# The two token halves of a projection in two runs, one PSUM bank after the other, in a four-layer hybrid trunk

## The edit

The loop over the two token halves (q, one PSUM bank each) moves from the inside to the outside. A projection of n blocks now runs all its 3n matmuls into the first bank and then all 3n into the second; 24 and 24 for eight blocks. Before, the halves took turns from one matmul to the next. The waits ahead of single blocks stand in the first run alone. Number, operands and results of the matmuls are the same, and the semaphore still counts up with the very last one.

```diff
             n = len(x)
-            for k in range(n):
-                if k in before:
-                    pe.wait_ge(*before[k])
-                for p, (w, v) in enumerate(((0, 0), (0, 1), (1, 0))):
-                    for q in range(2):
+            for q in range(2):
+                for k in range(n):
+                    if k in before and q == 0:
+                        pe.wait_ge(*before[k])
+                    for p, (w, v) in enumerate(((0, 0), (0, 1), (1, 0))):
                         mm = pe.matmul(out[:, q], wr[:, slot, w, b0 + k], x[k][v][:, q * HALF:(q + 1) * HALF],
                                        start=start and k == 0 and p == 0, stop=stop and k == n - 1 and p == 2)
             if inc is not None:
```

## The program it belongs to

```python
for i in range(DEPTH):
    a = rms_norm(h, norm_mix_g[i])
    y = mixer_i(a, ...)                  # mla, hgrn2, s5, retention
    h = h + y
    f = conv_glu_ffn(rms_norm(h, norm_ffn_g[i]), ffn_w_up[i], ffn_conv_w[i], ffn_conv_b[i], ffn_w_down[i])
    h = h + f
return h[:, N_META:]

def conv_glu_ffn(a, w_up, conv_w, conv_b, w_down):
    u = a @ w_up                         # 1024 -> 5632
    u = causal_depthwise_conv(u, conv_w) + conv_b      # width 3
    gate, val = split(u)
    return (silu(gate) * val) @ w_down   # 2816 -> 1024
```

## Where the time went without the edit

| | |
|---|---|
| time, median of 3 runs | 3506.8 us (3504.56 to 3507.42) |
| span of the profiled execution | 3502.8 us |
| TensorE matmul busy | 3042.4 us (87%), 24344 instructions |
| TensorE weight loads busy | 2847.5 us (81%), 24344 instructions |
| VectorE busy | 2287.8 us (65%) |
| GpSimd busy | 1537.3 us (44%) |
| ScalarE busy | 935.4 us (27%) |
| matmuls of `project` (L224), x from `xs` | 13056, 1659.5 us |
| matmuls of `project` (L224), x from `hid` | 6528, 803.4 us |
| chain that ended last | PE 46%, of it L224 36%; DVE 36%; issue 13% |

### Its profile

One profiled execution on the slowest core, in us unless ns is written; L12 is line 12 of the kernel. 1 busy time (PEld: TensorE's weight loads), 2 busy tenths in 40 slices (PEclk: granted clock), 3 DMA queues, 4 the chain that ended last, 5 costly groups with the idle time before them and its releaser, 6 DMA issues.

```text
span 3502.8 us, 62449 instructions
## 1 busy us (share of the span) xinstructions
PE 3042.4 (87%) x24344; PEld 2847.5 (81%) x24344; DVE 2287.8 (65%) x3035; ACT 935.4 (27%) x1276; POOL 1537.3 (44%) x670
## 2 busy tenths in 40 slices
PE   5788899999788799989454469999999999989999
PEld 5555599999788699989444469999998988789999
DVE  5566568861677758881699975888144345478850
ACT  3122233332433233332100113333221221122221
POOL 4111055565222155555445435555643332356663
PEclk9789899999899899999677779999999999999999
DMA  3001022233111122223100002222332222112232
GB/s 110 25 27 33 19 79 84 86 107 98 60 54 48 36 73 84 84 85 103 54 1 0 0 15 89 78 87 87 112 103 77 82 67 73 55 56 89 84 104 83
DMA packets 66509, 235.52 MB, mean 67 GB/s; under 512 B 8144, under 2 KB 9040, under 8 KB 65616
## 3 DMA queue, kind: packets, MB, share of 16 engines
q1 hardware_dynamic: 63648, 225.77, 21.3%
q10 hardware_dynamic: 2736, 7.94, 0.7%
HBM read 231.58 MB, written 2.10 MB: 67 GB/s over the span
## 4 chain that ended last, share of the span: by engine, by line
PE 46%; DVE 36%; issue 13%; DVEq 2%; ACT 1%; POOL 1%; DMA 0%; ACTq 0%; POOLq 0%
PE ps L224 36%; DVE scr L426 7%; DVE scr L423 6%; DVE ub L417 4%; DVE scr L420 3%; PE ps L237 2%; DVE work L1550 2%; PE ps L245 1%; PE ps L1810 1%; DVEq L420 1%; DVE work L1046 1%; PE ps L990 1%; DVE spare L1546 1%; DVE work L792 1%; DVE scr L1538 1%
## 5 line engine op out<-in xcount | busy, mean ns | idle before, releaser
L224 PE MATMUL ps<-xs,wr 128*128 128x264 f32 x13056 | 1659.5, 288 | 71.3 <-POOL xs L336 31.6
L224 PEld LDWEIGHTS ps<-xs,wr 128*128 128x128 f32 x13056 | 1623.0, 192 | 105.0 <-issue 61.5
L212 POOL TENSOR_TENSOR wr<-raw,wr 128x1024 fp32r<-128x1024 f32 x422 | 1103.5, 2617 | 1291.0 <-ACT wr L204 1288.2
L224 PE MATMUL ps<-hid,wr 128*128 128x264 f32 x6528 | 803.4, 286 | 28.2 <-POOL wr L212 13.8
L224 PEld LDWEIGHTS ps<-hid,wr 128*128 128x128 f32 x6528 | 799.0, 190 | 32.3 <-POOL wr L212 15.6
L204 ACT ACTIVATE wr<-raw 128x1024 fp32r<-128x1024 f32 x422 | 442.1, 1050 | 442.2 <-PE ps L224 438.6
L426 DVE SCALAR_TENSOR_TENSOR scr<-ub,convp,scr 128x528 f32<-128x528 f32 x176 | 469.2, 2666 | 24.0 <-DVE scr L423 0.6
L443 DVE TENSOR_TENSOR h<-ps,h 128x528 f32 x32 | 22.7, 708 | 358.1 <-PE ps L224 357.7
L487 POOL TENSOR_TENSOR hid<-scr,hid 128x528 f32 x88 | 137.3, 1561 | 222.8 <-ACT hid L459 222.8
L423 DVE SCALAR_TENSOR_TENSOR scr<-ub,convp,scr 128x528 f32<-128x528 f32 x176 | 205.2, 1166 | 26.6 <-DVE scr L420 17.4
L1363 PE MATMUL ps<-spare,work 128*128 128x256 f32 (+1 forms) x288 | 83.5, 460 | 131.5 <-ACT spare L1618 131.2
(11 more groups left out here) (265 smaller groups left out, 2643.2 us busy)
## 6 DMA issues: line engine op xcount, KB each, us to landing
raw<-in_stream SPq DMA_DIRECT2D x422, 512.0 KB, 3.6
work<-in_ret_tab ACTq DMA_DIRECT2D x4, 1056.0 KB, 5.5
h<-in_h SPq DMA_DIRECT2D x8, 264.0 KB, 5.8
out<-h SPq DMA_DIRECT2D x8, 256.0 KB, 4.6
work<-in_s_b ACTq DMA_DIRECT2D x1, 1024.0 KB, 5.1
work<-in_s_c ACTq DMA_DIRECT2D x1, 1024.0 KB, 6.8
convp<-in_convp ACTq DMA_DIRECT2D x4, 88.0 KB, 1.9
work<-in_mla_tab ACTq DMA_DIRECT2D x1, 264.0 KB, 2.6
```

The costliest lines, as they stand in the source:

```text
L212: pool.tensor_tensor(wr[:, s, 1].rearrange("p a b -> p (a b)"), raw[:, s, :], wr[:, s, 0].rearrange("p a b -> p (a b)").bitcast(F32), ALU. ...
L224: mm = pe.matmul(out[:, q], wr[:, slot, w, b0 + k], x[k][v][:, q * HALF:(q + 1) * HALF], start=start and k == 0 and p == 0, stop=stop and ...
```

## Forecast, written ahead of the run

TensorE's waits inside projections were taken to lie on the path: first tiles 7.5 + 5 us and output projections 3 us, about 15 us slower. Predicted 3520 us, range 3506 to 3533; faster 0.12, same 0.23, slower 0.65.

## On the chip

Run time went up by 0.68%.

The changed kernel takes 3531.4 us (median of four runs, 3525.74 to 3532.08) against 3507.11 us before (four runs); the ratio is 1.0068 with a 95% interval of 1.0055 to 1.0080. That is 24 us slower, on the side and inside the range that were forecast, 1.6 us from its upper end. The two profiled executions differ by a little more, 3530.3 - 3502.8 = 27.5 us of span.

The account below looks back on a forecast made before the run.

Parts of the forecast that it names:

- The waits of a first tile: First tiles of stages: three end 2.5 us later where TensorE already waited, four lose 1.0 to 1.5 us by new waits.
- That all of this lies on the path: Norm sums queue behind the first tile, then VectorE's chain and the spread: its delays, 7.5 + 5 us, delay the kernel.
- The other projections with a wait inside: Output projections with inner waits: S5 once, up to 2.5 us, last retention head 1.5 us; 3 us in the sum.
- That a projection without inner waits does not change: Inside projections without inner waits: matmuls and weight loads stay as many, so no change is expected.
- The other side of the forecast: Half the bank-changing price saved in some 10,000 matmuls on the chain: 55 us gained, near 3467 us; faster had chance 0.12.

## Review

### Why the prediction was right, and where its sum was off

The forecast was some 15 us slower, 3520 us in a range of 3506 to 3533. The change is slower because of where the waits stand, and to a lesser part because the same matmuls go on at a slightly slower pace. With the two runs (all matmuls of one token half, then all of the other) only in projections that have a wait inside, the kernel lost 18.9 us outside the MLA stage behind its first tile, where the granted clock wanders from kernel to kernel; with the two runs only in all the others it lost 9.4 us there; the whole change lost 27.1 us there. (By time the whole change is 24 us slower, 3531.4 against 3507.11 us, and the two parts are 17.4 and 19.6 us; in the profiled execution of the second, 8.3 us lie in that MLA stage, which holds the same matmuls in the whole change and loses 0.1 us there.)

*The waits of a first tile.* A stage begins with a projection of one tile, 48 matmuls, whose eight x blocks are still being made; each has its own wait. The step: 21 matmuls instead of 42 are done when the last x block is needed, so 21 x 0.121 = 2.5 us are lost where TensorE waited for it already, and 1.0 to 1.5 us where it did not. It was right in its mechanism: the four first tiles that had no wait became 1.1, 1.7, 1.2 and 1.7 us longer, with 21 matmuls, a new wait and 27 matmuls in the timeline. The three that waited already were mis-sized, at 3.4, 4.0 and 4.1 us instead of 2.5. In the third feed-forward block the wait grew from 1.78 to 4.23 us, and the 27 matmuls behind it ran at a granted clock of 0.66 and took 5.08 us, where the first block's 27 took 3.54 us at 1.00. That is 1.5 us in this tile: 2.5 + 1.5 = 4.0. In the MLA stage and the fourth feed-forward block, the other two that waited already, the 27 took 5.14 and 5.82 us; there the six matmuls behind the wait had been slow before too, 1.69 us in place of 1.00 (the trace has no granted clock for the first 50 us, so in MLA it is read from these lengths). Moving work from ahead of a wait to behind it costs that work's time, and the clock on top where the matmuls behind the wait run at the lower level. In all, the first tiles lost 17.2 us, where 12.5 were forecast.

*That all of this lies on the path.* The step took every delay of a first tile for a delay of the kernel. This held in part; the HGRN and S5 stages up to their outputs and the four up projections came out 4.1 us shorter in all. In HGRN the first tile's delay had slack. Behind the first tile come the matmuls that sum the squares for the norm, and on them waits VectorE's chain of small operations (from L260). In HGRN VectorE starts this chain only after it has worked on a parameter block (from L1019), and the load of that block ended behind the start of the sums, at 878.22 us against 875.65 before and at 884.78 against 884.01 after:

```profile
878.22 0.50 DVE L1019 MEMSET work<- 128x528 f32 x1 [3.81 <-DMA scr<-in_hgrn_par]
...
884.40 0.30 DVE L260 TENSOR_SCALAR ub<-ps 128x132 f32<-128x132 f32 x1
```

```profile
884.78 0.50 DVE L1019 MEMSET work<- 128x528 f32 x1 [3.73 <-DMA scr<-in_hgrn_par]
...
891.01 0.29 DVE L260 TENSOR_SCALAR ub<-ps 128x132 f32<-128x132 f32 x1
```

The sums moved by 884.01 - 875.65 = 8.4 us, but the chain by 6.6 us, which is what the stage had lost when it began (6.7 us). In the third feed-forward block another 1.1 us came back, because the norm chain now began after GpSimd's weight split instead of under it (before, then after):

```profile
2179.20 2.40 POOL L212 TENSOR_TENSOR wr<-raw,wr 128x1024 fp32r<-128x1024 f32 x1 [1.60 <-ACT wr L204]
2179.41 2.27 DVE L269 CAST ub<-ub 128x132 f32<-128x132 int32 x1
```

```profile
2191.14 2.37 POOL L212 TENSOR_TENSOR wr<-raw,wr 128x1024 fp32r<-128x1024 f32 x1 [1.61 <-ACT wr L204]
...
2195.43 0.23 DVE L269 CAST ub<-ub 128x132 f32<-128x132 int32 x1
```

Before, GpSimd's split ran from 2179.20 to 2181.60 us, over just this operation; after, it had ended at 2193.51 us. In the fourth block 0.9 us came back because the clock was up again sooner: the tile behind the sums took 6.74 us before and 6.09 after, and the sums 0.67 and 0.43.

```profile
3110.21 6.74 PE L224 MATMUL ps<-xs,wr 128*128 128x264 f32 x48
```

```profile
3136.52 6.09 PE L224 MATMUL ps<-xs,wr 128*128 128x264 f32 x48
```

The 0.8 us of the S5 stage, which has no first tile, are not explained.

*The other projections with a wait inside.* The step gave 3 us for the S5 and retention outputs. With runs only at waits, HGRN and S5 outputs together lost 0.3 us and retention 1.1 us. The down projections were left out of the sum, and these lost 2.1 us in that kernel, 0.8 us in each of three of them: 0.5 by a longer wait for the feed-forward's hidden values (hid), and the rest about the slower pace, since a third of their matmuls go in runs there. The first of them, before and then after the whole change:

```profile
740.87 16.60 PE L224 MATMUL ps<-hid,wr 128*128 128x264 f32 x132
758.26 111.68 PE L224 MATMUL ps<-hid,wr 128*128 128x264 f32 x924 [0.80 <-POOL wr L212]
```

```profile
745.77 13.65 PE L224 MATMUL ps<-hid,wr 128*128 128x264 f32 x108
760.74 115.87 PE L224 MATMUL ps<-hid,wr 128*128 128x264 f32 x948 [1.32 <-POOL hid L487]
```

The late blocks of hid are now wanted after 108 matmuls instead of 126, and come too late: a wait of 1.32 us stands in place of one of 0.80 us.

*That a projection without inner waits does not change.* This step failed. Instructions and data are the same, but 432 unbroken matmuls at the full clock took 52.65 us instead of 52.12, 1.2 ns more each. In the first two feed-forward up projections, with 2016 matmuls each, 2.4 us would be lost by this and 0.1 us was: VectorE, whose work makes up the chain there, hides it. In the down projections, the retention stage and the outputs of HGRN and S5 the chain goes through TensorE, and there lie 8.5 of the 9.4 us (3.6, 3.5 and 1.4). The 1.4 us hold a gain and a loss of 1.5 us by the clock in two tiles, so the pace is shown by the long rows, and its sum over the kernel only to a us or two.

*The other side of the forecast.* It was that a part of the matmul's time above 110 ns (264 columns at 2.4 GHz) is a price of changing PSUM banks, which writing one bank at a time would save. The experiments show no such price: the old operand order with 24 matmuls in a row into one bank took 52.12 us for the 432, and the changed order with the bank alternating took 52.67. So the order of the operands sets the pace and the bank does not. Which operand it is stays open: halves in turns with the changed weight order gave 52.90 us, halves in runs with the old weight order 52.71 us.

The sum of the prediction was about 15 us and the time moved by 24, the traces outside the MLA stage by 27. Most of the difference is the pace, about 9 us, which was not foreseen; the clock, some 4 us in the three first tiles that waited already, and the 4 us that came back cancel. That the time still fell inside the range was in part luck: the range was given for the waits, and the term that was put at nothing filled most of its upper half.

### What to carry to other kernels

When a loop nest is turned over, look first at what stands behind each wait inside it: the work that can be done while an operand is late should stay ahead of the wait, and a wait made longer may cost the clock for what follows. A reordering that leaves the instructions the same can still move their pace by a per cent; one long unbroken run of the same count in either trace shows that at once. And a delay of one engine's queue is a loss only where nothing else was going to be late.

### What the runs showed of the hardware

The distance between two projection matmuls of 264 columns, each with a weight load, is 120.7 ns in the old operand order and 121.8 to 122.3 ns in the three others, at the full clock (means of the distances under 145 ns); the PSUM bank has no part in it (120.7 and 121.9 ns with the banks taken the other way). The Trainium skill, "TensorE: Matmul & The Clock Gate", section "Back-to-back issue gap", gives N / 2.4 + 2.5 ns for a matmul by itself at the full clock, an estimate of 112.5 ns for 264 columns, and says that in a stream of weight loads and matmuls both set the spacing. The streams of these traces lie 8 ns and more above that estimate, which fits the second statement; no run here has a matmul by itself, and none tells how the two share those 8 ns.

A short VectorE operation took 2.27 us instead of 0.23 while a GpSimd operation on the weights was under way, and ended within 0.1 us of that one's end (2181.68 and 2181.60 us). This fits the Trainium skill, "SBUF — State Buffer", section "Terms", by which VectorE and GpSimd share a pair of ports, locked for a whole instruction.

The MLA stage behind its first tile, whose matmuls are the same in number and shape in all of these kernels, took between 6.2 us less (granted clock 0.84) and 8.3 us more (0.80) than before (0.82). A difference of a few us between two kernels is therefore read stage by stage and not from the total alone.
